# A three-layer network on one core: steps of block one and the odd layer set apart, the first four delta heads turned early for the output product

**Profiler page.** One profiled execution on the slowest core, in us unless ns is written; L12 is line 12 of the kernel. 1 busy time (PEld: TensorE's weight loads), 2 busy tenths in 40 slices (PEclk: granted clock), 3 DMA queues, 4 the chain that ended last, 5 costly groups with the idle time before them and its releaser, 6 DMA issues.

```text
span 2226.9 us, 29112 instructions
## 1 busy us (share of the span) xinstructions
PE 2166.8 (97%) x11701; PEld 1844.3 (83%) x11701; DVE 1265.4 (57%) x1850; ACT 1087.4 (49%) x1716; POOL 163.5 (7%) x166
## 2 busy tenths in 40 slices
PE   8999999999999999999999999999999999899999
PEld 6789878878888888888887888889988887788887
DVE  5554555575455555555556444755567556767565
ACT  6453455564444444444445445654455655556343
POOL 1001020001000000000000000000002000000431
PEclk9999999999999999999999999999999999999999
DMA  7655555556566566666665666655557654556226
GB/s 233 200 150 161 162 152 181 188 154 187 189 189 190 188 189 190 187 190 190 198 199 188 199 192 186 206 146 146 168 168 246 220 159 140 148 159 180 77 68 208
DMA packets 202471, 393.55 MB, mean 177 GB/s; under 512 B 12753, under 2 KB 51929, under 8 KB 200928
## 3 DMA queue, kind: packets, MB, share of 16 engines
q1 hardware_dynamic: 194896, 361.67, 53.6%
q0 software_dynamic: 7264, 29.95, 3.9%
q10 hardware_dynamic: 176, 0.07, 0.0%
HBM read 383.18 MB, written 8.45 MB: 176 GB/s over the span
## 4 chain that ended last, share of the span: by engine, by line
PE 87%; DVE 7%; ACT 3%; issue 1%; DMA 1%; ACTq 0%; POOL 0%; DVEq 0%
PE gemm L1179 26%; PE gemm L1181 25%; PE gemm L1180 25%; PE bank L1162 4%; DVE w_lo L2115 3%; ACT w_hi L1700 1%; PE bank L1257 1%; DVE arena L2556 1%; PE bank L1577 1%; DMA w_raw<-in_ev_w_out 0%; PE bank L1284 0%; PE bank L1283 0%; PE bank L1567 0%; PE bank L1282 0%; PE bank L1583 0%
## 5 line engine op out<-in xcount | busy, mean ns | idle before, releaser
L2115 DVE TENSOR_TENSOR w_lo<-w_raw,w_hi 128x1024 fp32r<-128x1024 f32 (+5 forms) x712 | 869.1, 1226 | 707.7 <-ACT w_hi L1700 706.3
L1700 ACT ACTIVATE w_hi<-w_raw 128x1024 fp32r<-128x1024 f32 (+5 forms) x712 | 726.6, 1026 | 640.7 <-PE gemm L1181 596.9
L1179 PE MATMUL gemm<-w_hi,xA_hi 128*128 128x512 f32 (+6 forms) x1952 | 761.7, 390 | 10.4 <-DVE w_lo L2115 8.2
L1181 PE MATMUL gemm<-w_hi,xA_lo 128*128 128x512 f32 (+6 forms) x1952 | 742.6, 380 | 0.0
L1180 PE MATMUL gemm<-w_lo,xA_hi 128*128 128x512 f32 (+6 forms) x1952 | 742.1, 380 | 0.0
L1179 PEld LDWEIGHTS gemm<-w_hi,xA_hi 128*128 128x128 f32 x1952 | 369.8, 189 | 71.8 <-DVE w_lo L2115 11.4
L1181 PEld LDWEIGHTS gemm<-w_hi,xA_lo 128*128 128x128 f32 x1952 | 369.1, 189 | 60.5
L1180 PEld LDWEIGHTS gemm<-w_lo,xA_hi 128*128 128x128 f32 x1952 | 370.3, 190 | 55.4
L1179 PE MATMUL gemm<-w_hi,xB_hi 128*128 128x512 f32 x896 | 354.0, 395 | 0.0
L1181 PE MATMUL gemm<-w_hi,xB_lo 128*128 128x512 f32 x896 | 349.4, 390 | 0.0
L1180 PE MATMUL gemm<-w_lo,xB_hi 128*128 128x512 f32 x896 | 348.9, 389 | 0.0
(11 more groups left out here) (342 smaller groups left out, 1254.3 us busy)
## 6 DMA issues: line engine op xcount, KB each, us to landing
w_raw<-in_w_up SPq DMA_DIRECT2D x128, 512.0 KB, 3.8
w_raw<-in_w_down SPq DMA_DIRECT2D x128, 512.0 KB, 4.3
w_raw<-in_ev_w_in SPq DMA_DIRECT2D x112, 512.0 KB, 3.7
w_raw<-in_w_in SPq DMA_DIRECT2D x64, 512.0 KB, 3.8
w_raw<-in_od_w_in SPq DMA_DIRECT2D x64, 458.0 KB, 3.6
w_raw<-in_w_out SPq DMA_DIRECT2D x32, 512.0 KB, 3.8
w_raw<-in_ev_w_out SPq DMA_DIRECT2D x32, 512.0 KB, 4.5
w_raw<-in_od_w_in SPq DMA_DIRECT2D x32, 512.0 KB, 4.3
```

The costliest lines, as they stand in the source:

```text
L1179: pe.matmul(out, xh, hi, start=(k0 + j == 0), stop=False)
L1181: t = pe.matmul(out, xl, hi, start=False, stop=(k0 + j == nk - 1))
L1700: act.activation(k.w_hi[:, j % SPLIT_SLOTS, 0:GRAN * w], piece, ACT.Copy).then_inc(s["w_hi_made"], 1)
L2115: dve.tensor_tensor(k.w_lo[:, slot, cols], k.raw[:, j % RAW_SLOTS, cols], k.w_hi[:, slot, cols].bitcast(F32), ALU.subtract).then_inc(s["w_ ...
```

**Starting point.**

| What | Value |
|---|---|
| Time, median of 3 runs | 2231.95 us (2229.75 to 2232.68) |
| Profiled execution's own time | 2228.18 us |
| Its span | 2226.9 us |
| TensorE (PE) busy | 2166.8 us, 97% |
| VectorE (DVE) busy | 1265.4 us, 57% |
| ScalarE (ACT) busy | 1087.4 us, 49% |
| GpSimd (POOL) busy | 163.5 us, 7% |
| HBM traffic over the span | 176 GB/s |

**Computes.**

```python
def first_block(x, ...):                       # block one
    h = rmsnorm(x, g_mix_pre)
    mix = hybrid_mixer(h, w_in, w_out, ...)    # 4 mixers of 8 heads: NSA, MoBA, forgetting, dilated
    x = x + rmsnorm(mix, g_mix_post)
    h2 = rmsnorm(x, g_mlp_pre)
    y = square(relu(h2 @ w_up)) @ w_down       # hidden width 8192
    return x + rmsnorm(y, g_mlp_post)

def odd_layer(x, ...):                         # the last layer; an even layer stands between
    proj = rmsnorm_2(x, norm_g) @ w_in
    xc, zc, qd, kd, vd, zd, a_pre, b_pre = split_cols(proj, OD_SIZES)
    xconv = causal_dwconv(xc, conv_c_w) + conv_c_b           # 4 taps
    yc = rg_lru(xconv, gate_w, gate_b, lam) * silu(zc)       # gated linear recurrence
    q, k, v = split(silu(causal_dwconv(concat([qd, kd, vd]), conv_d_w)), 3)
    q, k = l2norm(q), l2norm(k)                              # 8 heads of 128
    beta = sigmoid(b_pre)
    g = -exp(a_log) * softplus(a_pre + dt_bias)
    od = gated_delta_chunkwise(q, k, v, beta, g)             # triangular inverse of each chunk, then the state
    yd = rmsnorm_2(od, onorm_g) * silu(zd)
    return concat([yc, yd]) @ w_out
```

**Change tried.** It has these parts.

- Delta core: the step behind `core_scores` is now followed by a product tile, for each half of the heads.
- End of the delta core: while the second half's state is formed, the first four heads are turned for the output product, in two steps; the norm's squares of the other four heads' first 128 tokens go there too. Then four product tiles are asked for ahead of the last two turns. The loads of the first part's sums move ahead of those turns, and `od_out_b` starts on the first four heads. In the norm the product with the gate stands ahead of the scaling by row.
- Last tile of `od_out_b`: it is computed for one half of the tokens and then the other; each half is added and stored on its own, by SyncE's queue and not GpSimd's.
- Reload of the staging buffer in `od_out_a`: three tiles after the store, not right behind it.
- Odd layer: the recurrence's second copy on ScalarE no longer waits for VectorE's taps; its rates are a stage of their own, one step later; the delta rule's turns wait until another tile stands behind the tile group that they read; `delta_sums` moves into the turns.
- Block one: the doubled copies of the compressed keys and values are made a step ahead, as is the block gathering; there is one more step behind the compression's GELU; the forgetting gate's sums are cut in two; three mixers use their two banks in the other order, and their first output turn goes ahead of the last heads' steps.

```diff
@@ product
+            elif evac == "evac_stage" and g + 2 < len(groups):
+                self.later.append([3, lambda g=g: self.add("stage_reload", g=g)])
@@ pairs
-            b = 2 + n % 2
+            b = 2 + (n % 2 if mixer == 0 else 1 - n % 2)
@@ plain
-        for _ in self.small_attention(range(at, at + HEADS)):
+        for slot, _ in enumerate(self.small_attention(range(at, at + HEADS))):
             if m == 1 and self.landed("in2"):
                 next(self.gates, None)
-            yield
-        yield from self.mixer_out(m)
+            if slot == 2 * HEADS + 3:
+                next(self.mixer_out(m, (0,)))
+            yield
+        yield from self.mixer_out(m, (2,))
@@ nsa
+        self.add("cmp_twice", which=0)
+        yield
         for which in range(2):
             self.add("cmp_pairs", which=which, u=self.use(3))
+            if which == 0:
+                self.add("cmp_twice", which=1)
             yield
...
+        self.add("cmp_blocks", which=0)
         yield
         yield
         self.add("cmp_bias")
         yield from self.compress(0)
+        self.add("cmp_blocks", which=1)
@@ odd_layer
+        summed = []
+
         def core():
             yield from self.delta_core()
-            for tt in range(TT):
-                self.add("norm_squares", h=4, tt=tt)
+            self.add("norm_squares", h=4, tt=1)
             self.add("delta_norm", h=4)
-            yield 1
-            yield from self.delta_out()
-
-        fill(core(), self.product("od_out_a", "B", range(8), "evac_stage"))
-        for g in range(4):
-            self.add("y_load", g=g, used=(self.uses[0], self.uses[1]))
-        run(self.product("od_out_b", "B", range(8, 16), "evac_out"))
+            summed.append(True)
+            for _ in range(4):
+                yield 1
+            for c in (0, 2):
+                self.delta_out(4, c, c // 2)
+
+        def out():
+            yield from self.product("od_out_a", "B", range(8), "evac_stage")
+            while not summed:
+                yield
+            for g in range(4):
+                self.add("y_load", g=g, used=(self.uses[0], self.uses[1]))
+            yield from self.product("od_out_b", "B", range(8, 16), "evac_out")
+
+        fill(core(), out())
@@ rg_lru
-        yield from staggered(range(8), [turn, conv, None, None, gates, squash, ratio], until=lambda n: all(
+        yield from staggered(range(8), [turn, conv, None, None, gates, squash, rates, ratio], until=lambda n: all(
@@ delta_rows
-        for _ in range(2):
-            yield
-        self.add("delta_sums")
-        yield
...
-        ready = lambda n: self.landed("od_d", n * P, (n + 1) * P)
-        yield from staggered(range(16), stages, until=ready)
+        ready = lambda n: self.settled("od_d", n * P, (n + 1) * P)
+        for slot, _ in enumerate(staggered(range(16), stages, until=ready)):
+            if slot == 2:
+                self.add("delta_sums")
+            yield
@@ delta_core
                 self.add("core_scores", q=q, tt=tt, u=self.at["keys", tt][1], u_decay=self.at["decay", tt][1])
-            yield
+            yield 1
...
             self.add("core_second", q=q, u=u)
+            if q:
+                self.add("delta_gain")
+                self.delta_out(0, 0, 1)
+                self.add("norm_squares", h=4, tt=0)
             yield 1
             u = self.at["core_last", q] = self.use(0)
             self.add("core_last", q=q, u=u)
+            if q:
+                self.delta_out(0, 2, 2)
             yield 1
@@ TensorE: product
+        if i + 1 == len(order.tiles):
+            last_product(slot, pair, w, x, chunks)
+            return
...
+    def last_product(slot, pair, w, which, chunks):
+
+        for _, (_, b, n) in chunks:
+            e.wait_ge(k.bank_read[b], n)
+        for tt in range(TT):
+            out = k.gemm[pair][tt][:, 0:w]
+            for j, (xc, _) in enumerate(chunks):
+                hi, lo = (m[:, slot, j * w:(j + 1) * w] for m in (k.w_hi, k.w_lo))
+                xh, xl = (a[which][:, xc, tt * P:(tt + 1) * P] for a in (k.x_hi, k.x_lo))
+                pe.matmul(out, xh, hi, start=False, stop=False)
+                pe.matmul(out, xh, lo, start=False, stop=False)
+                t = pe.matmul(out, xl, hi, start=False, stop=(j + 1 == len(chunks)))
+            t.then_inc(s["half_done"], 1)
@@ ScalarE: rg_conv
-                       scale=k.v("od_conv_c_w_2", 24 + n), bias=k.v("od_conv_c_b_2", n)).then_inc(s["conv_begun"], 1)
-        a.wait_ge(s["convolved"], n + 1)
+                       scale=k.v("od_conv_c_w_2", 24 + n), bias=k.v("od_conv_c_b_2", n))
         act.activation(c[:, :, 1024 + n * P:1024 + (n + 1) * P], by_tokens(k.bank[b][:, T:2 * T]),
-                       ACT.Copy).then_inc(k.bank_read[b], 1)
+                       ACT.Copy).then_inc(s["conv_begun"], 1)
@@ VectorE: evac_out
-        add_product(k.view(OD_K, TT, D)[:, :, c0:c0 + w], group, w, i)
+        to = k.view(OD_K, TT, D)[:, :, c0:c0 + w]
+        if g < 3:
+            add_product(to, group, w, i)
+            return
+        for tt in range(TT):
+            wait.wait_ge(s["half_done"], tt + 1)
+            dve.tensor_tensor(to[:, tt, :], k.gemm[group % 2][tt][:, 0:w], to[:, tt, :], ALU.add).then_inc(s["half_summed"], 1)
@@ SyncE
+    def evac_out(name, g, c0, w, group, i):
+        if g < 3:
+            return
+        for tt in range(TT):
+            wait.wait_ge(s["half_summed"], tt + 1)
+            sp.dma_start(k.out[0][tt * P:(tt + 1) * P, c0:c0 + w], k.view(OD_K, TT, D)[:, tt, c0:c0 + w]).then_inc(
+                s["last_stored"], 16)
```

More of the change, by code:

```diff
@@ L485, in result, with mixer_out @@
         self.add("result", n=n, u=self.at["weigh", n])
-    def mixer_out(self, m):
-        for c in (0, 2):
+    def mixer_out(self, m, cs=(0, 2)):
+        for c in cs:
             b = (3, 2)[c // 2]
@@ L519, in fox_gates @@
         self.add("fox_sums")
-        for _ in range(5):
+        yield
+        self.add("fox_scan")
+        for _ in range(4):
             yield
@@ L571, in compress @@
     def compress(self, which):
-        self.add("cmp_blocks", which=which)
-        yield
         u = self.at["cmp_hidden", which] = self.use(3)
@@ L805, in squash, with rates @@
             self.add("rg_squash", n=n, u=self.at["rg_gates", n])
+        def rates(n):
+            self.add("rg_rates", n=n)
         def ratio(n):
             self.add("rg_ratio", n=n)
-        yield from staggered(range(8), [turn, conv, None, None, gates, squash, ratio], until=lambda n: all(
+        yield from staggered(range(8), [turn, conv, None, None, gates, squash, rates, ratio], until=lambda n: all(
             self.settled("od_c", c, c + P) for c in (n * P, 1024 + n * P)))
@@ L943, in delta_core, with delta_out @@
             self.add("core_last", q=q, u=u)
+            if q:
+                self.delta_out(0, 2, 2)
             yield 1
[L946 to L956, removed]
+    def delta_out(self, h, c, b):
+        u = self.use(b)
+        self.add("delta_out", h=h, c=c, b=b, u=u, n=self.turn())
+        for j in range(2):
+            self.ready["B", 8 + h + c + j] = ("bank", b, u + 1)
 SIGNALS = (
@@ L974 @@
     "rel_squared", "rel_mean", "rel_root", "rel_unit", "rel_masked", "mlstm_gated", "mlstm_min", "mlstm_log", "mlstm_top", "mlstm_exp", "summed",
-    "rg_min", "rg_log", "rg_ready", "conv_begun", "convolved", "rg_gated", "rg_powers", "rg_ratios", "rg_roots",
+    "rg_min", "rg_log", "rg_ready", "conv_begun", "rg_gated", "rg_powers", "rg_ratios", "rg_roots",
     "rg_scanned", "rg_tanh", "rg_mixed", "rg_hi_made", "rg_lo_made", "beta_tanh", "rate_min", "rate_log", "rates_summed",
     "rates_exp", "delta_squares", "delta_squared", "delta_mean", "delta_root", "delta_unit", "first_level", "operands_made",
-    "norm_squared", "norm_mean", "norm_root", "delta_normed", "half_made",
+    "norm_squared", "norm_mean", "norm_root", "delta_normed", "half_made", "half_done", "last_stored", "half_summed",
     "dve_chain", "act_chain")
@@ L1290, in mixer_out @@
         else:
-            free(2, order.at["weigh", MOBA_AT + HEADS * m - 1] + 1)
+            free(2, order.at["weigh", MOBA_AT + HEADS * (m - 1) + 2 * c + 3] + 1)
         free(b, u)
@@ L1477, in rg_gates @@
         e.wait_ge(s["rg_landed"], 16)
-        e.wait_ge(s["convolved"], n + 1)
+        e.wait_ge(k.bank_read[n % 2], order.at["rg_turn", n] + 1)
         free(b, u)
@@ L1937, in rg_conv @@
         act.activation(k.view(OD_C + 6144, 8, T)[:, n, :], k.bank[b][:, 0:T], ACT.Identity,
-                       scale=k.v("od_conv_c_w_2", 24 + n), bias=k.v("od_conv_c_b_2", n)).then_inc(s["conv_begun"], 1)
-        a.wait_ge(s["convolved"], n + 1)
+                       scale=k.v("od_conv_c_w_2", 24 + n), bias=k.v("od_conv_c_b_2", n))
         act.activation(c[:, :, 1024 + n * P:1024 + (n + 1) * P], by_tokens(k.bank[b][:, T:2 * T]),
-                       ACT.Copy).then_inc(k.bank_read[b], 1)
```

(58 more changed lines are left out.)

**Effect.** New time over old: 0.9912, so faster.

The changed kernel takes 2212.72 us (median of 4 runs, 2208.31 to 2216.54) against 2232.31 us before: ratio 0.9912, interval 0.9899 to 0.9924. That is 19.6 us faster. The two profiled executions differ by less, 2228.18 and 2212.41 us, because the profiled one of before lies some 4 us under that kernel's median.

A forecast was written before the change was run, and what follows sets the result against it. TensorE, busy 97% of the span, was taken as the bound, so only its waits and the last store could shrink. Terms of 4.5, 4.5, 2.5 and 1.2 sum to 12.7 us, less 2.5: about 2222 us, 2213 to 2231 in 8 of 10.

The forecast's parts named there:

- the odd layer's term: Odd layer: gates' 4.1 us and transposes' 3.7 and 2.1 us of waits, 9.9 in all, about half going, 4.5 us.
- the 4.7 us of waits for split weights: Moved steps delay weight splits elsewhere, as engines work in order; splits already cost 4.7 us, so 2.5 us taken off.
- The delta core: First join of the block inverse: a product tile per half of the heads covers waits for VectorE, 4.5 of 4.9 us.
- The end: Behind the last matmul: two adds of 1.30 us halved, 0.65 us gone and about as much of the store, 1.2 together.
- Block one: Block one: the 3.0 us wait for doubled keys goes if copies are made a step ahead; 2.5 us counted.
- The way to the other side: Odd layer's input product end: held-back convolutions leave TensorE waiting uncovered; with block one's displaced splits, 2238 us; slower 0.09.

**Why the prediction was right in direction and too small.**

**The outcome.** The kernel became 19.6 us faster (2232.31 to 2212.72 us); a fall of 10 us to 2222 had been forecast, with 2213 us as the lower end. The main cause, worth about half of the gain, is one part of the change: in the odd layer's recurrence the computing of the rates on ScalarE became a step of its own, behind the next convolution's beginning. Put alone into the kernel before, it took off 10.3 us (ratio 0.9954); taken out of the changed kernel, it left 2221.7 us, 9 us more. Without it the whole change came to ratio 0.9954 as well, about the 10 us that had been forecast.

**How it works.** ScalarE runs its steps in order. Before, the rates stood in the step of the gates' tanh and waited there for a product of VectorE, 7.7 us in all in seven waits between 1780 and 1860 us. The beginning of the next convolution stood behind them, VectorE waited 9.7 us in six times for it before it could start the taps, and TensorE's gates waited 4.1 us for the taps. One step later the product is there: VectorE's wait for the convolutions and TensorE's for the gates were both nothing with the rates alone. The waits for split weights a little later went from 4.7 to 0.9 us in the same run. That the stage does this is shown; that it does so by moving each later step half a tile against the product tiles, so that ScalarE's split no longer stands behind a wait for the recurrence's scans (4.3 us before, 2.4 with the rates alone), is read from the traces and not tried apart.

**The step that failed: the odd layer's term.** The prediction took three of the waits there, 9.9 us, believed the change would take half, and counted 4.5 us. The stretch of the odd layer's input products gave 14.3 us (215.6 to 201.3 us over the same 68 weight tiles, and 201.5 in two other runs with the same parts). It failed in three ways, the first above all.

- It gave the gain to the convolution that no longer holds ScalarE and to the turns held back. Alone, the first shortened the stretch by 3.7 us and the time by 0.12%, and the second, the delta rule's rows, shortened it by 2.1 us and left the time as it was (ratio 0.9997). The rates stage, which alone took 11.5 us off the stretch, was not named at all.
- It set the 4.7 us of waits for split weights down as a danger and took 2.5 us off for them. They went as well: a late split is what a held ScalarE looks like from TensorE's side.
- It counted waits at their listed length. TensorE had 10.8 us less of listed waits between 1780 and 2050 us, and its idle time in the stretch fell by as much (14.1 to 3.2 us). The other 3.4 us are busy time: the same matmuls took 201.5 us before and 198.1 after, at a granted clock of 0.98 and 0.99. One tile behind the wait for the eviction was 3.74 us long before, at 0.68, and 2.61 after.

**The delta core.** A product tile in front of the first join was to cover 4.5 us. The wait of 4.9 us for VectorE is gone as said. But the joins of the second four heads now wait 2.2 us for GpSimd's masks, and a product 1.5 us for the heads just turned, so that TensorE's idle time in the core fell by 1.2 us only (8.24 to 7.07). The core's stretch of 17 tiles took 122.6 to 123.7 us in four executions with the old core and 118.7, 118.7, 120.4 and 122.6 with the new one, on average 3.2 us less. Most of that is busy time that goes with the clock: the two runs at 118.7 had a granted clock of 1.00, the other two 0.99 and 0.97, the four with the old core 0.96 or 0.97. Whether fewer waits gave that clock was not tried, so that 3.2 us came near the 4.5 is in part luck.

**The end.** The last tile's add and store by halves was to give 1.2 us; from the start of the last two tiles to the end of the span 10.6 us became 8.8, so 1.8. Behind the last matmul stands one add of 0.69 us in place of two of 1.30, and behind the add 2.5 us in place of 3.6. Neither this part nor the core's was tried alone; both sizes are read from the traces.

**Block one.** Making the doubled keys a step ahead was to give 2.5 us. It did take the wait from 3.0 to 0.7 us, and at weight tile 84 of the program's 712 the changed kernel was 6 us ahead. All of it was given back by tile 88, where block one's products stand until the second mixer is through: the gap there grew from 4.4 to 9.0 us and the tile behind it from 2.8 to 4.9. With block one put back the kernel took 2214.1 us (ratio 0.9923), with it changed 2212.7 (0.9912), and the intervals overlap, so the 2.5 us are neither shown nor ruled out. TensorE's waits in block one fell from 11.2 to 8.0 us, and its mean clock from 0.98 to 0.95, so in the profiled execution the gain went into a longer gap and a lower clock behind it. Why the gap is longer stays open. A weight split on VectorE that met an add of GpSimd took 3.70 us in place of 1.23 there, but 2.71 before too. Taking one empty step out of block one did not shorten the gap to its old length (7.5 us) and left the time at 2211.1 us. With 14.3, 3.2 and 1.8 us from the other three, and block one put at nothing, the parts make 19.3 us of the 19.6.

**The way to the other side.** The prediction's danger was that convolutions of the last values run over the end of the input product uncovered. They did not: the products and steps there stand in the same order in both kernels from tile 655 on, and the distance between the two kernels stayed at 10.2 us from tile 651 to tile 681.

**What to carry to other kernels.**

When TensorE waits for a chain over two other engines, follow it back and look at what stands in front of the late operation in its engine's own order, not only at what it needs. A step that begins with ready data and then waits for another engine in its middle is a candidate to be cut at the wait; here that one cut was worth about as much as all else in the change. A wait for split weights may be a sign of the same hold-up and belongs on the side of the gain.

**What the runs showed of the hardware.**

A VectorE operation with two inputs in SBUF and an add of GpSimd hold each other up. In three traces a weight split on VectorE that began within GpSimd's add ended 1.07 or 1.08 us behind that add, so that it took 2.71, 3.70 and 4.16 us in place of 1.23. It goes the other way too: the same add took 3.60 us in the trace where no split was running when it began and 4.58 in the two where one was. VectorE's scalings out of PSUM kept their 0.48 us within such an add. The Trainium skill says in "SBUF — State Buffer", section "SBUF: two separate sides", that a VectorE operation with two SBUF inputs and a GpSimd operation that reads SBUF share a port pair as an exclusive lock, held for a whole instruction by the one that starts first; the three traces agree.

Fewer waits did not mean a higher clock: in block one TensorE's waits fell by 3 us and its granted clock from 0.98 to 0.95 on average over 300 us, and in the stretch of the longest gap, 285 to 325 us, it was 0.86 against 1.00. From 308 to 312 us it was 0.50, which is 1.2 GHz, after TensorE had stood in three waits of 4.5 us together since 299 us: the tile behind the gap took 4.9 us in place of 2.8. The gap's length alone does not decide it: the run with the rates stage alone, with block one and the gap as before, took 4.4 us for that tile. Five executions with block one as before started that tile within a range of 4 us.
